# Experts of a two-layer diffusion block: from 256-slot blocks with stationary weights to 128-slot blocks with stationary rows

**Profiler page.** One profiled execution on the slowest core, in us unless ns is written; L12 is line 12 of the kernel. 1 busy time (PEld: TensorE's weight loads), 2 busy tenths in 40 slices (PEclk: granted clock), 3 DMA queues, 4 the chain that ended last, 5 costly groups with the idle time before them and its releaser, 6 DMA issues.

```text
span 4065.3 us, 66911 instructions; the slowest of 8 cores (3992.3 to 4065.3 us)
## 1 busy us (share of the span) xinstructions
PE 3430.2 (84%) x23683; PEld 2082.4 (51%) x23683; DVE 1578.0 (39%) x2972; ACT 1085.1 (27%) x2459; POOL 656.4 (16%) x742
## 2 busy tenths in 40 slices
PE   1488899998999995899999971999999998899980
PEld 1254554444445442455544551776777775567750
DVE  0366664444445454666644441121112121111215
ACT  0655552224211114555522430111111111111112
POOL 0011000000000000000000015333333333233312
PEclk9999999999999996899999975999999999999995
DMA  9644101333212001000013479084948949991127
GB/s 203 167 66 66 25 9 24 64 60 62 45 24 47 16 17 22 14 14 14 9 32 68 91 147 192 17 146 79 184 87 166 182 80 201 163 165 33 33 70 282
DMA packets 182385, 343.96 MB, mean 85 GB/s; under 512 B 107696, under 2 KB 120880, under 8 KB 179504
## 3 DMA queue, kind: packets, MB, share of 16 engines
q0 software_dynamic: 104224, 252.48, 35.0%
q1 hardware_dynamic: 75536, 78.81, 7.0%
q10 hardware_dynamic: 2304, 8.39, 0.6%
HBM read 1046.76 MB, written 61.34 MB: 273 GB/s over the span
## 4 chain that ended last, share of the span: by engine, by line
PE 79%; DMA 5%; issue 5%; DVE 4%; ACT 3%; another core or an unknown queue 3%; DVEq 0%; ACTq 0%; POOL 0%; POOLq 0%; SPq 0%
PE psbig L157 31%; PE psbig L501 22%; PE psbig L483 6%; PE ptb L483 5%; PE psbig L318 4%; PE ptb L287 3%; DMA s_wada<-wada 2%; PE psbig L305 2%; PE psbig L307 2%; PE psbig L270 2%; DMA xtok<-s_xstg 1%; PE psbig L310 1%; PE psbig L167 1%; ACT s_sq L520 1%
## 5 line engine op out<-in xcount | busy, mean ns | idle before, releaser
L501 PE MATMUL psbig<-s_hb,s_w 128*128 128x256 bf16 x8096 | 975.3, 275 | 74.4 <-DMA s_w<-wexp,s_widx 38.7
L501 PEld LDWEIGHTS psbig<-s_hb,s_w 128*128 128x128 bf16 x8096 | 796.0, 99 | 281.7 <-issue 88.7
L1015 DVE TENSOR_TENSOR s_ab<-s_sl,psbig 128x256 bf16<-128x256 f32 x506 | 213.0, 421 | 1137.3 <-PE psbig L501 1036.5
L1142 POOL DMA_INDIRECT s_w<-wexp,s_widx x506 | 500.4, 989 | 895.8 <-PE ptb L483 856.8
L157 PE MATMUL psbig<-s_hT,s_rm 128*128 128x512 bf16 (+1 forms) x2624 | 586.5, 376 | 16.8 <-ACT s_yaT L611 5.5
L697 ACT ACTIVATE s_sl<-psbig 128x256 f32<-128x256 f32 x506 | 194.9, 385 | 1205.0 <-PE psbig L501 1187.3
L157 PEld LDWEIGHTS psbig<-s_hT,s_rm 128*128 128x128 bf16 x2624 | 259.1, 100 | 303.2 <-issue 54.5
L157 PE MATMUL psbig<-s_hT,s_rf 128*128 128x512 bf16 (+1 forms) x1760 | 350.3, 359 | 1.9 <-issue 1.5
L483 PE MATMUL psbig<-s_w,s_ab 128*128 128x512 bf16 x1012 | 303.7, 382 | 12.9 <-DVE s_ab L1015 11.7
L483 PE MATMUL ptb<-s_w,s_ab 128*128 128x512 bf16 x1012 | 302.8, 381 | 0.0
L157 PEld LDWEIGHTS psbig<-s_hT,s_rf 128*128 128x128 bf16 x1760 | 171.7, 98 | 176.9 <-issue 10.3
(11 more groups left out here) (156 smaller groups left out, 3145.3 us busy)
## 6 DMA issues: line engine op xcount, KB each, us to landing
s_rm<-wmix POOLq DMA_DIRECT2D x56, 768.0 KB, 7.5
ybuf<-s_ys SPq DMA_DIRECT2D x23, 1024.0 KB
s_w<-wexp POOLq DMA_DIRECT2D x22, 768.0 KB
s_rf<-wffn POOLq DMA_DIRECT2D x18, 768.0 KB, 10.4
s_wada<-wada POOLq DMA_DIRECT2D x12, 1024.0 KB, 22.5
s_rwa<-wadaL POOLq DMA_DIRECT2D x48, 256.0 KB, 4.1
hs<-s_zt SPq DMA_DIRECT2D x46, 256.0 KB, 5.3
s_xT<-xT SPq DMA_DIRECT2D x8, 1024.0 KB, 60.1
```

What stands on the lines that cost most here:

```text
L501: ins = t.matmul(K.banks[n][:, 0:BT], lhsT=w[:, k, :], rhs=K.hb[b % 2][:, k, :], start=(k == 0), stop=(k == 7))
L1015: v.tensor_tensor(out=K.eact[j % 4][:], in0=K.esil[j % 2][:], in1=K.banks[(j % 2) * 2 + 1][:, 0:BT], op=ALU.mult).then_inc(K.eab.sem, K.ea ...
L1142: p.indirect_dma_start(out=K.W[j][:], out_offset=None, in_=K.wexp_d, in_offset=bass.IndirectOffsetOnAxis(ap=K.widx[:, b * NJ + j:b * NJ + ...
```

**Old kernel.**

| | us |
|---|---|
| median of three runs | 4064.09 (4062.14 to 4089.31) |
| the profiled execution | 4066.34 |
| its span, slowest core (core 5) | 4065.3 |
| spans of the eight cores | 3992.3 to 4065.3 |
| first to last gate/up matmul (line 501) | 2528.4 to 3942.1 |
| PE busy, share of the span | 3430.2 (84%) |
| idle PE before line 501, until expert weights landed | 38.7, in 24 waits |
| idle PE before line 501, until a block's rows landed | 35.5, in 2 waits |

**Computes.**

```python
def swiglu(h, wg, wu, wd):
    return (jax.nn.silu(h @ wg) * (h @ wu)) @ wd

logits = (h @ w_router).astype(jnp.float32)
top_val, top_idx = lax.top_k(logits, 2)
top_p = jax.nn.softmax(top_val, axis=-1)
combine = jnp.einsum('...k,...ke->...e', top_p, jax.nn.one_hot(top_idx, 8, dtype=jnp.float32))
y = sum(combine[..., e:e+1] * swiglu(h, w_exp_gate[e], w_exp_up[e], w_exp_down[e]) for e in range(8))
x = x + g2 * y
return rmsnorm(x, norm_final)
```

**Change tried.** Blocks have 128 slots, and there are 39 of them. A slab now holds 256 hidden channels (128 x 6144), so an expert has 11; the first three (ND) have two buffers, the other eight one. The rows are stationary in the gate/up product, whose 512 moving columns are 256 of gate and 256 of up; the activations then come out row-major and are transposed by TensorE. Rows are gathered from a token-ordered copy by a table per block, which VectorE and TensorE make by comparisons and one-hot matmuls. The output of a block, multiplied by its probabilities and the layer's gate, is added by an indirect DMA into the residual in DRAM; these scatters follow each other. The last part loads the residual, normalises and stores. Apart from this, the slabs of layer 1's modulation weights, loaded during layer 0's attention, get eight buffers instead of two.

```diff
-BT = 256
-NB = 23
+BT = 128
+NB = 39
+NP = 11
+ND = 3
...
+def loc(i, b):
+    return NP + i if i < ND and b % 2 else i
...
+    for q in range(4):
+        pe.wait_ge(K.rmap, q)
...
+        for c in range(8):
+            ins = t.matmul(K.banks[4][:, 0:NV3], lhsT=K.mA[q % 2][:, c * 128:(c + 1) * 128], rhs=K.mR[q % 2][:, c, :], start=(q == 0 and c == 0), stop=(q == 3 and c == 7))
...
+    def rows_t(b):
+        pe.wait_ge(K.ldh[b % 2], b)
+        if b > 0:
+            pe.wait_ge(K.hbc, b - 1)
+        for k in range(8):
+            ins = t.transpose(out=K.ptb[1][:, k * 128:(k + 1) * 128], in_=K.hrow[b % 2][:, k * 128:(k + 1) * 128], identity=K.identb[:])
...
+    def gate_up(s):
+        b, i = divmod(s, NP)
...
+        pe.wait_ge(K.ldw[loc(i, b)], b)
+        w = v3(K.W[loc(i, b)][:, 0:4096], 8)
+        for k in range(8):
+            ins = t.matmul(K.banks[s % 3][:, :], lhsT=K.hbT[b % 2][:, k * 128:(k + 1) * 128], rhs=w[:, k, :], start=(k == 0), stop=(k == 7))
...
+    def act_t(s):
...
+        for j in range(2):
+            ins = t.transpose(out=K.etb[s % 2][:, j * 128:(j + 1) * 128], in_=K.eact[s % 3][:, j * 128:(j + 1) * 128], identity=K.identb[:])
...
+    def down(s):
...
+        for j in range(2):
             for h in range(2):
...
+                o = 4096 + j * 1024 + h * 512
+                ins = t.matmul(K.accs[h][:, :], lhsT=K.eacT[s % 3][:, j * 128:(j + 1) * 128], rhs=K.W[loc(i, b)][:, o:o + 512],
+                               start=(i == 0 and j == 0), stop=(i == NP - 1 and j == 1))
...
+    rows_t(0)
+    for s in range(NB * NP + 2):
+        b, i = divmod(s, NP)
+        if s < NB * NP:
+            gate_up(s)
+        if 1 <= s <= NB * NP:
+            act_t(s - 1)
+        if i == 5 and b + 1 < NB:
+            rows_t(b + 1)
+        if s >= 2:
+            down(s - 2)
...
+    def evac(b):
+        dve.wait_ge(K.ed, b * NP + NP - 1)
...
+        for h in range(2):
+            ins = v.scalar_tensor_tensor(out=K.yst[b % 2][:, h * 512:(h + 1) * 512], in0=K.accs[h][:, :], scalar=K.sprob[:, b:b + 1], in1=K.abc[:, h * 512:(h + 1) * 512],
+                                         op0=ALU.mult, op1=ALU.mult)
...
+    def rows(b):
+        if b >= 2:
+            pool.wait_ge(K.htp, b - 2)
+        p.indirect_dma_start(out=K.hrow[b % 2][:], out_offset=None, in_=K.hx_d, in_offset=bass.IndirectOffsetOnAxis(ap=K.gidx[:, b:b + 1], axis=0),
+                             bounds_check=bnd, oob_is_err=False).then_inc(K.ldh[b % 2].sem, K.ldh[b % 2].tick(b))
...
+    def weights(b, i):
+        if i < ND:
+            if b >= 2:
+                pool.wait_ge(K.ed, (b - 2) * NP + i)
+        else:
+            pool.wait_ge(K.ed, (b - 1) * NP + i)
...
+    def scatter(b):
+        pool.wait_ge(K.eys, b)
+        if b > 0:
+            pool.wait_ge(K.scat, b - 1)
...
+        p.indirect_dma_start(out=K.xk_d, out_offset=bass.IndirectOffsetOnAxis(ap=K.sidx[:, b:b + 1], axis=0), in_=K.yst[b % 2][:], in_offset=None,
+                             bounds_check=bnd, oob_is_err=True, compute_op=ALU.add).then_inc(K.scat.sem, K.scat.tick(b))
...
     for b in range(NB):
...
+        if b + 1 < NB:
+            for i in range(ND):
+                weights(b + 1, i)
+        if 1 <= b < NB - 1:
+            rows(b + 1)
+        if b >= 1:
+            scatter(b - 1)
+        if b + 1 < NB:
+            for i in range(ND, NP):
+                weights(b + 1, i)
+    scatter(NB - 1)
```

More of the change, by code:

```diff
@@ L73, in wait_all @@
             self.seen[sig] = v
-BT = 256
-NB = 23
-NSLOT = NB * BT
+BT = 128
+NB = 39
+NP = 11
+ND = 3
+NV3 = 3 * NB
 RC = {}
 _o = 0
-for _n, _w in (("wdesc", 8), ("thr", 8), ("bio", NB), ("sio", NJ), ("pio", 1), ("seg", 128), ("ust", 128)):
+for _n, _w in (("wdesc", 8), ("thr", 128), ("bio", NB), ("sio", NP), ("pio", 1), ("seg", 128), ("iota", 128), ("bth", NB + 1), ("tok", 16), ("dump", 2), ("ust", 128)):
     RC[_n] = (_o, _w)
@@ L187, in mod1 @@
         for m in range(48):
-            pe.wait_ge(K.ldada1[m % 2], m)
-            slab = v3(K.ada1_t[m % 2][:], 8)
+            pe.wait_ge(K.ldada1[m % 8], m)
+            slab = v3(K.ada1_t[m % 8][:], 8)
             for k in range(8):
@@ L487, in pe_program @@
[L487 to L505, removed]
+    def rows_t(b):
[4 more added lines that the diff above has]
+            ins = t.transpose(out=K.ptb[1][:, k * 128:(k + 1) * 128], in_=K.hrow[b % 2][:, k * 128:(k + 1) * 128], identity=K.identb[:])
+        ins.then_inc(K.htp.sem, K.htp.tick(b))
@@ L688, in act_program, with rows_copy @@
     row_bcast("nf", K.shbc, 2)
[L689 to L697, removed]
+    def rows_copy(b):
+        act.wait_ge(K.htp, b)
+        if b >= 2:
+            act.wait_ge(K.eg, (b - 1) * NP - 1)
+        a.activation(out=K.hbT[b % 2][:], in_=K.ptb[1][:, :], func=AF.Copy).then_inc(K.hbc.sem, K.hbc.tick(b))
+    act.wait_all(K.ldhx)
     for i in range(2):
         act.wait_all(K.stx[i])
[L701 to L709, removed]
+    rows_copy(0)
+    for s in range(NB * NP + 1):
+        b, i = divmod(s, NP)
+        if s < NB * NP:
+            act.wait_ge(K.eg, s)
+            if s >= 3:
+                act.wait_ge(K.eab, s - 3)
+            elif s == 0:
+                act.wait_ge(K.rt, "end")
+            a.activation(out=K.esil[s % 3][:], in_=K.banks[s % 3][:, 0:256], func=AF.Silu).then_inc(K.esl.sem, K.esl.tick(s))
+        if s >= 1:
+            act.wait_ge(K.etp, s - 1)
+            if s >= 4:
+                act.wait_ge(K.ed, s - 4)
+            a.activation(out=K.eacT[(s - 1) % 3][:], in_=K.etb[(s - 1) % 2][:, 0:256], func=AF.Copy).then_inc(K.ecp.sem, K.ecp.tick(s - 1))
+        if i == 5 and b + 1 < NB:
+            rows_copy(b + 1)
+    act.wait_all(K.scat)
+    for c in range(1, 16, 2):
+        a.dma_start(out=K.xb[c][:], in_=K.xk_d[c * 128:(c + 1) * 128, :]).then_inc(K.ldxb[c].sem, K.ldxb[c].tick(c))
     sst = K.sst
@@ L990, in dve_program @@
         done(v.tensor_reduce(out=ex[5 + i], in_=tt, axis=AX.X, op=ALU.add), "s", i, 1)
-        done(v.tensor_copy(out=K.pos[:, i, :], in_=ex[5 + i]), "pos", i)
-    cb3 = K.cmpt[:, 0:NB * 8].rearrange("p (b e) -> p b e", e=8)
-    eid, bas, gt = K.tnw[:, 0:NB], K.tnw[:, 32:32 + NB], K.tnw[:, 64:64 + NB]
+    dve.wait_all(K.ldhx)
+    for q in range(4):
+        i, c0 = q // 2, (q % 2) * 8
+        ps = ex[5 + i][:, c0:c0 + 8]
+        mA, mR, mG, mb = K.mA[q % 2], K.mR[q % 2], K.mG, K.mb
+        if q >= 2:
+            dve.wait_ge(K.mapm, q - 2)
+        done(v.tensor_tensor(out=mG, in0=ps.unsqueeze(2).to_broadcast([128, 8, NB + 1]), in1=rcv("bth").unsqueeze(1).to_broadcast([128, 8, NB + 1]), op=ALU.is_ge), "G", q)
+        done(v.tensor_reduce(out=mb, in_=mG, axis=AX.X, op=ALU.add), "mb", q)
+        v.tensor_tensor(out=mR[:, :, 2 * NB:3 * NB], in0=mG[:, :, 0:NB], in1=mG[:, :, 1:NB + 1], op=ALU.subtract)
+        done(v.scalar_tensor_tensor(out=mb, in0=mb, scalar=-128.0, in1=ps, op0=ALU.mult, op1=ALU.add), "mo", q)
+        v.tensor_tensor(out=v3(mA, 8), in0=mb.unsqueeze(2).to_broadcast([128, 8, 128]), in1=rcv("iota").unsqueeze(1).to_broadcast([128, 8, 128]), op=ALU.is_equal)
+        v.tensor_tensor(out=mR[:, :, 0:NB], in0=mR[:, :, 2 * NB:3 * NB], in1=rcv("tok")[:, c0:c0 + 8].unsqueeze(2).to_broadcast([128, 8, NB]), op=ALU.mult)
+        v.tensor_tensor(out=mR[:, :, NB:2 * NB], in0=mR[:, :, 2 * NB:3 * NB], in1=pr[:, i, c0:c0 + 8].unsqueeze(2).to_broadcast([128, 8, NB]), op=ALU.mult).then_inc(
+            K.rmap.sem, K.rmap.tick(q))
@@ new lines, in dve_program @@
+    mp = K.banks[4]
+    dve.wait_ge(K.mapm, 3)
+    done(v.tensor_copy(out=K.gidx[:], in_=mp[:, 0:NB]), "gidx")
+    dmp = rcv("dump")
+    done(v.tensor_scalar(out=K.mG[:, 0, 0:NB], in0=mp[:, 2 * NB:3 * NB], scalar1=dmp[:, 0:1], scalar2=dmp[:, 1:2], op0=ALU.mult, op1=ALU.add), "dump")
+    done(v.tensor_tensor(out=K.sidx[:], in0=K.mG[:, 0, 0:NB], in1=mp[:, 0:NB], op=ALU.add), "sidx")
+    done(v.tensor_copy(out=K.sprob[:], in_=mp[:, NB:2 * NB]), "sprob")
+    cb3 = K.mR[0].rearrange("p a b -> p (a b)")[:, 0:NB * 8].rearrange("p (b e) -> p b e", e=8)
@@ L994, in dve_program @@
+    tb = K.mA[0]
+    eid, b1, b2, gt = (tb[:, i * 64:i * 64 + NB] for i in range(4))
     done(v.tensor_tensor(out=cb3, in0=em[1].unsqueeze(1).to_broadcast([128, NB, 8]), in1=rcv("bio").unsqueeze(2).to_broadcast([128, NB, 8]), op=ALU.is_le), "w", 0)
     done(v.tensor_reduce(out=eid, in_=cb3, axis=AX.X, op=ALU.add), "w", 1)
-    done(v.tensor_scalar(out=bas[:, 0:1], in0=eid[:, 0:1], scalar1=0.0, scalar2=BIG, op0=ALU.is_equal, op1=ALU.mult), "w", 2)
-    done(v.tensor_tensor(out=bas[:, 1:NB], in0=eid[:, 1:NB], in1=eid[:, 0:NB - 1], op=ALU.is_equal), "w", 3)
@@ L998, in dve_program @@
[L998 to L1003, removed]
+    v.memset(b1[:, 0:1], 1.0)
@@ new lines, in dve_program @@
+    v.memset(b2[:, 0:1], 1.0)
+    v.tensor_scalar(out=gt, in0=eid, scalar1=7.5, scalar2=None, op0=ALU.is_gt)
+    v.tensor_tensor(out=b1[:, 1:NB], in0=eid[:, 1:NB], in1=eid[:, 0:NB - 1], op=ALU.is_equal)
```

(162 more changed lines are left out.)

145 lines of the change are left out of this document (74 added, 71 removed).

**Effect.** Change in run time: +10.8%.

The changed kernel takes 4527.56 us (median of three; 4491.03 to 4633.60) against 4064.09: 1.108 times as long, 95% interval 1.102 to 1.114, so slower by some 11% where a time within 1% was the likeliest forecast.

A forecast was written before the change was run, and what follows sets the result against it. TensorE was to set the pace while an expert stays resident, the weight DMA at each change. 4,064 + 45 (stage) - 33 (before it) - 43 (end) gave about 4,035, with the clock 4,045 us; range 3,965 to 4,130.

The forecast's parts named there:

- a time within 1%: Whole kernel: time within 1% of the old kernel's, chance 0.42; faster by over 1% 0.35, slower by over 1% 0.23.
- eight of eleven: Change of expert: eight of the new expert's eleven slabs overwrite slabs still in use.
- halving the block halves the window: Expert stage: with blocks of 128 the window for hiding a weight load halves.
- The time of a block: Expert stage: 132 matmuls of 512 columns (28.8 us) and 30 transposes, about 31.3 us per block; 39 are 1,221.
- The end of the kernel: After the stage: 124 us become some 80, with one last scatter-add, then load, normalise, store; 43 less in the sum.
- The loss of the old kernel to its loads: Old expert stage: of 1,414 us, 1,320 are passes and about 90 are waits.
- The saving of padding: Expert stage: 39 blocks at 1,221 us instead of 23 at 1,320, removing about 100 us of padding.
- seven changes of expert at about 33 us cost 230 us: Expert stage: last slab lands about 95 us after the old expert's last block began; TensorE wants it after 60.
- the gather of the next block's rows in the same queue: Change of expert: row gather and scatter share the weights' queue; the last slab lands after about 95 us.
- 3.9 us per 768 KB: Old expert stage: passes stand 3.9 us apart where weights arrive late, so an expert needs 22 x 3.9 = 86 us.
- The way to the other side: Changes of expert: slow accumulating scatter in the weights' queue and half-speed clock after waits, another 12 us each, giving 4,130.
- The forecast saving of 33 us: Before the first block: 32 row scatters and the transposing load go, saving some 33 of 78 us.

**Why the prediction was wrong.**

**The main cause.** The kernel became 11% slower because loading an expert's weights, which cost the old kernel about 70 us in all, costs the changed one 681: with all weight gathers skipped it takes 3,810 us instead of 4,491, and the old one 3,994 instead of 4,066. Of the 681, the order in which row gather and weights stand in GpSimd's DMA queue and the second loading of three slabs make 343 (without both: 4,148 us). The other 338, measured as what skipping all gathers still saves once those two are gone (4,148 to 3,810), come from the shorter block: eight of eleven slabs can be replaced only from the old expert's last block on, and a block now lasts 30 us instead of 58, while the load lasts about 102. This last cause rests on the sum of lengths below; no run gave the changed kernel a longer window.

**What the prediction had right.** The mechanism, that halving the block halves the window behind which a load hides. The time of a block, nearly: it said 31.3 us; a pass takes 2.70 us and a block 30.2. The end of the kernel without gathers and combining passes: it said 43 us less, and it is about 60 (121 to 60). The loss of the old kernel to its loads: it said 90 us, and skipping them saved 72. The saving of padding, "about 100 us", came out by luck: without loads in either kernel the stage of the slowest core is 106 us shorter (1,341 to 1,235), but only as waits of 41 us that nobody had forecast stand against a block 1.1 us shorter than forecast; on three cores without these waits the stage is 1,180.

**The step that failed: "seven changes of expert at about 33 us cost 230 us."** They cost 681, about 97 each. Three things are missing from the 33: the place of the row gather in the queue and three second copies, both put at nothing, and part of the time of a load.

1. *The row gather behind the weights.* The prediction put the gather of the next block's rows in the same queue and counted its transfer. It did not ask at which position it stands one block later. In the first block of a new expert, the gather for the second block is issued behind eight slabs and three copies, and TensorE, which works in program order, needs these rows in its sixth pass. One such wait was 69.3 us. A block earlier, the gather for the first block stands behind three slabs, and TensorE waited 17.9 us for it. Issuing each gather two blocks ahead, before the weights, took the kernel from 4,491 to 4,300 us. By the Trainium skill, page "DMA: Bandwidth & Descriptors", section "Two DMAs through the same engine are not ordered", descriptors within one queue of one DMA engine start in order. The trace agrees: 256 KB issued at 2712.03 arrived at 2792.98, and in the 65 us from 2725 on the queue wrote 11.07 MB, seven slabs.

2. *Fourteen slabs, not eleven.* Slabs 0 to 2 have two buffers, used by odd and even blocks. The comparison that decides on a load looks two blocks back, so a new expert's first three slabs are loaded for its first block and again for its second. The diff shows it; the sum counted "eight of eleven" and nothing for the second copies. Leaving them out saved 214 us (4,491 to 4,277), 31 per change. With the gathers issued early as well the kernel took 4,148 us, so the two together are worth 343 and not the sum of the two.

3. *The rate.* The prediction read 3.9 us per 768 KB, or 86 us per expert, off passes in which TensorE waited for each slab. In the changed kernel the DMA wrote 170 GB/s while TensorE stood at a row gather: 4.6 us per 768 KB and 102 us per expert. In the old kernel too, as the stretch from 2640 to 2790 us with one load in it shows (GB/s in 40 slices):

```profile
GB/s 0 0 5 0 0 142 201 109 174 203 164 167 168 164 164 164 173 157 179 138 137 159 250 270 192 159 170 179 147 176 149 202 208 204 220 158 44 0 5 299
```

The 3.9 us were read from the stretch near its end with 202 to 220 GB/s; most of the load ran at 140 to 180. The rate goes with what the neighbouring core does. Two stretches of the changed kernel, for cores 0 and 1, and one for cores 2 and 3:

```profile
core 0: us, PE busy (x) PEld busy (x) DVE busy (x) ACT busy (x) POOL busy (x), PEclk, DMA share, GB/s
2665.00:2684.00 19.00, 0.27 (x2) 0.13 (x2) 0.84 (x2) 1.22 (x4) 0.00 (x0) 0.63 1.01 214
2725.00:2790.00 65.00, 0.00 (x0) 0.00 (x0) 0.00 (x0) 0.00 (x0) 0.00 (x0) 0.50 1.01 170
core 1: us, PE busy (x) PEld busy (x) DVE busy (x) ACT busy (x) POOL busy (x), PEclk, DMA share, GB/s
2665.00:2684.00 19.00, 19.00 (x100) 8.99 (x98) 3.67 (x9) 4.62 (x14) 6.97 (x7) 1.00 0.03 1
2725.00:2790.00 65.00, 25.45 (x122) 11.40 (x120) 5.35 (x12) 6.04 (x18) 11.50 (x11) 0.69 1.01 170
core 2: us, PE busy (x) PEld busy (x) DVE busy (x) ACT busy (x) POOL busy (x), PEclk, DMA share, GB/s
...
2725.00:2790.00 65.00, 19.00 (x99) 8.90 (x96) 4.78 (x10) 5.37 (x16) 9.54 (x10) 0.67 1.02 213
core 3: us, PE busy (x) PEld busy (x) DVE busy (x) ACT busy (x) POOL busy (x), PEclk, DMA share, GB/s
...
2725.00:2790.00 65.00, 61.62 (x314) 28.82 (x312) 11.24 (x24) 15.24 (x43) 27.05 (x26) 0.97 0.23 33
```

Core 0 writes 214 GB/s while core 1 moves next to nothing and 170 while core 1 loads too; core 2 writes 213 beside a nearly idle core 3. Over the whole stage, in stretches of 10 us in which a core's DMA is fully busy, the median is 216 GB/s while the other core of its pair (0 and 1, 2 and 3, 4 and 5, 6 and 7) is nearly idle and 168 while it is fully busy; in the old kernel it is 214 and 170. The passes of the prediction fell into a stretch (2759 to 2769 us) in which core 5 wrote 205 GB/s and core 4 moved 73. The DMA reads twice what it writes, since the weights are f32 in DRAM: 2 x 170 = 340 GB/s beside a loading neighbour, some 430 without one. The same page of the Trainium skill, under "Specifications", gives about 358 GB/s as what one core gets from HBM, half of what a stack gives to two. The traces come near it while both cores load and go above it while one does; no run kept a neighbour from loading to show that this share is what limits.

With 102 us, and 9 before and between the slabs, the last slab lands 111 us after the old expert's last block began, and TensorE wants it after 57: an estimate of 54 us per change. The kernel with both other losses taken away shows 338 / 7 = 48.

**The way to the other side.** The prediction's strongest case for slower, 4,130 us, was a slow accumulating scatter and a low clock. Neither was needed. TensorE does run at its lower clock while it waits for slabs (1.2 instead of 2.4 GHz; the granted clock was 0.50 in the rows of core 0 above), but then the DMA sets the pace: in the kernel with the gathers first, eight matmuls took 3.57 instead of 1.89 us in passes that stood 8.6 to 10.1 us apart, about the 9.3 us in which a slab lands. And the accumulating scatters, which stay when the weight gathers are skipped, left the kernel at 3,810 us.

**Ahead of the first block.** The forecast saving of 33 us there was 6 in the changed kernel. The 32 scatters are gone, but GpSimd waited 34 us for the table of row numbers before it could issue the first block's row gather, and the gather, in the same queue as the first expert's slabs, took 25.11 us from issue to arrival, of which TensorE waited 10.3. No run tells the two apart. This is small beside the rest.

**What to carry to other kernels.**

When blocks get smaller and the buffers stay, ask what one whole load takes at the rate of whole loads, with the neighbouring core loading as well, and how much work the compute engine has between the moment the first buffer comes free and the moment the last one is needed; the average over the stage says nothing about it. Then follow every small transfer that shares a queue with large ones through the worst block, not the usual one, and issue it ahead of them by as many blocks as it has buffers. If a buffer is doubled by parity, count its loads twice.
